# Spreading the condition with TensorE and reordering the first loads of an eight-core decoder trunk

### Which function is being tuned?

```python
def rope_tables(positions, dtype):
    inv_freq = ROPE_THETA ** (-jnp.arange(0, ROT_DIM, 2, dtype=jnp.float32) / ROT_DIM)
    ang = positions.astype(jnp.float32)[..., None] * inv_freq
    return jnp.cos(ang)[:, :, None, :].astype(dtype), jnp.sin(ang)[:, :, None, :].astype(dtype)

cos, sin = rope_tables(positions, x.dtype)
c_act = jax.nn.silu(c)
for l in range(DEPTH):
    mod = (c_act @ ada_w[l] + ada_b[l])[:, None, :]
    sh1, sc1, g1, sh2, sc2, g2 = jnp.split(mod, 6, axis=-1)
    h = rms_norm(x, norm1_w[l]) * (1 + sc1) + sh1
    proj = h @ w_in[l]
    q, k, v, z, gates = jnp.split(proj, [Q_END, K_END, V_END, Z_END], axis=-1)
    ...   # rotary, windowed attention with sinks; spatial gating; merge
    x = x + g1 * (merged @ w_out[l])
    h2 = rms_norm(x, norm2_w[l]) * (1 + sc2) + sh2
    x = x + g2 * conv_ffn(h2, ...)
return rms_norm(x, final_norm_w)
```

### What was edited?

The condition is loaded as one row of 4 KB, first on SyncE's queue; TensorE spreads it over the partitions with two matmuls against a row of ones, into two banks, and ScalarE takes the silu from there, ahead of the squares. The positions come from memory already spread, second on ScalarE's queue. The constants are cut: the three columns of the rotation have a transfer and a semaphore of their own and go ahead of the columns and of the identity, and the row of valid positions goes with the masks, later. `PAIR` is made after the first norm.

```diff
+        COND_BANKS = (2, 6)
...
+            sp.dma_start(COND[0:1, :], cond).then_inc(cond_in, 16)
             for h in range(2):
                 k = slice(h * DT // 2, (h + 1) * DT // 2)
                 sp.dma_start(X[:, k], x[:, k]).then_inc(x_in[h], 16)
-            sp.dma_start(COND[:], cond.to_broadcast([P, D])).then_inc(cond_in, 16)
             load_scale(0)
...
-                    sp.dma_start(CST[:, C_MASK:], consts[:, C_MASK:]).then_inc(masks_in, 16)
+                    sp.dma_start(CST[:, C_VALID:], consts[:, C_VALID:]).then_inc(masks_in, 16)
...
             pe.wait_ge(ones_set, 1)
+            pe.wait_ge(cond_in, 16)
+            for h, bank in enumerate(COND_BANKS):
+                mm(PS[:, bank, :], ONES[0:1, :], COND[0:1, h * HALF:(h + 1) * HALF], start=True, stop=True).then_inc(cond_spread, 1)
...
             act.dma_start(CONDC[:], condc).then_inc(condc_in, 16)
-            act.dma_start(CST[:, 0:C_MASK], consts[:, 0:C_MASK]).then_inc(const_in, 16)
-            act.dma_start(POS[:], positions.to_broadcast([P, COLS_X])).then_inc(pos_in, 16)
+            act.dma_start(POS[:], positions).then_inc(pos_in, 16)
+            act.dma_start(CST[:, C_FREQ:C_VALID], consts[:, C_FREQ:C_VALID]).then_inc(turn_in, 16)
             act.dma_start(COL[:], cols).then_inc(cols_in, 16)
+            act.dma_start(CST[:, 0:C_FREQ], consts[:, 0:C_FREQ]).then_inc(const_in, 16)
             act.wait_ge(condc_in, 16)
             A(CONDC[:], CONDC[:], ACT.Silu).then_inc(condc_ready, 1)
+            for h, bank in enumerate(COND_BANKS):
+                act.wait_ge(cond_spread, h + 1)
+                ins = A(COND[:, h * HALF:(h + 1) * HALF], PS[:, bank, :], ACT.Silu)
+            ins.then_inc(cond_ready, 1)
             for k in range(DT):
-                if k == DT - 2:
-                    act.wait_ge(cond_in, 16)
-                    A(COND[:], COND[:], ACT.Silu).then_inc(cond_ready, 1)
                 squares(0, k)
...
             dve.wait_ge(pos_in, 16)
-            dve.wait_ge(const_in, 16)
+            dve.wait_ge(turn_in, 16)
...
+            dve.wait_ge(cond_ready, 1)
+            first_norm(users[0], users[1])
+            dve.wait_ge(const_in, 16)
             v.tensor_tensor(PAIR[:].rearrange("p (a n) -> p a n", a=2),
...
                             ALU.add).then_inc(pair_ready, 1)
-
-            dve.wait_ge(cond_ready, 1)
-            first_norm(users[0], users[1])
...
-            "positions": pos,
+            "positions": np.ascontiguousarray(np.broadcast_to(pos, (P, COLS_X))),
```

More of the change, by code:

```diff
@@ L475, in trunk_kernel @@
         scale_sum, shift_sum, shift_dots, shift_ready = (sem(n) for n in ("scale_sum", "shift_sum", "shift_dots", "shift_ready"))
-        cond_in, cond_ready, mod_ready = sem("cond_in"), sem("cond_ready"), sem("mod_ready")
+        cond_in, cond_spread, cond_ready, mod_ready = (sem(n) for n in ("cond_in", "cond_spread", "cond_ready", "mod_ready"))
         condc_in, condc_ready = sem("condc_in"), sem("condc_ready")
@@ L490, in trunk_kernel @@
         cv_pre, cv_silu, f_hi, f_ready = sem("cv_pre"), sem("cv_silu"), sem("f_hi"), sem("f_ready")
-        cols_in, const_in, masks_in, pos_in, sinks_in = (
-            sem(n) for n in ("cols_in", "const_in", "masks_in", "pos_in", "sinks_in"))
+        cols_in, const_in, turn_in, masks_in, pos_in, sinks_in = (
+            sem(n) for n in ("cols_in", "const_in", "turn_in", "masks_in", "pos_in", "sinks_in"))
         x_in = [sem(f"x_in{h}") for h in range(2)]
@@ L1297, in norm @@
                 wait_mod(dve, 6 * l + 3 * second)
+                dve.wait_ge(masks_in, 16)
                 shift = mod_cols(l, 3 * second)
```

### What does the profiler show before the change?

One profiled execution on the slowest core, in us unless ns is written; L12 is line 12 of the kernel. 1 busy time (PEld: TensorE's weight loads), 2 busy tenths in 40 slices (PEclk: granted clock), 3 DMA queues, 4 the chain that ended last, 5 costly groups with the idle time before them and its releaser, 6 DMA issues.

```text
span 666.0 us, 13287 instructions; the slowest of 8 cores (653.2 to 666.0 us)
## 1 busy us (share of the span) xinstructions
PE 611.5 (92%) x5574; PEld 562.1 (84%) x5574; DVE 397.2 (60%) x895; ACT 219.8 (33%) x465; POOL 16.8 (3%) x30
## 2 busy tenths in 40 slices
PE   3569999999999998789999979987999999989996
PEld 1468999888899998789999979976998889967773
DVE  1797556788777545788988869873354521241212
ACT  3244321133332100367677455412122321022212
POOL 0000001022000000000000010000000100000000
PEclk9559999999999999889999979996999999989998
DMA  8979999999899999937778799999999999999980
GB/s 220 298 245 308 309 323 334 332 351 301 230 313 340 340 307 348 331 112 248 240 257 284 208 332 341 323 332 339 338 339 328 332 319 318 337 321 345 330 294 17
DMA packets 36539, 197.56 MB, mean 297 GB/s; under 512 B 5248, under 2 KB 5888, under 8 KB 19712
## 3 DMA queue, kind: packets, MB, share of 16 engines
q1 hardware_dynamic: 35904, 196.16, 89.6%
q10 hardware_dynamic: 576, 0.56, 0.5%
HBM read 196.44 MB, written 0.26 MB: 295 GB/s over the span
## 4 chain that ended last, share of the span: by engine, by line
PE 76%; DMA 14%; DVE 5%; issue 2%; ACT 1%; SPq 0%; ACTq 0%; DVEq 0%
PE PS L758 39%; PE PS L738 11%; DMA ADA<-ada 8%; PE PS L739 5%; DMA WS<-weights 4%; PE PS L776 3%; PE PS L792 3%; PE PS L684 3%; DMA POS<-positions 2%; PE PS L898 2%; PE PS L897 2%; PE PS L899 2%; PE PS L711 2%; PE PS L910 2%; PE PS L695 1%
## 5 line engine op out<-in xcount | busy, mean ns | idle before, releaser
L758 PEld LDWEIGHTS PS<-HF,WS 128*64 128x64 f32 (+1 forms) x2164 | 184.1, 163 | 21.4 <-issue 17.8
L758 PE MATMUL PS<-HF,WS 128*64 128x66 f32 (+3 forms) x2164 | 193.7, 267 | 5.0 <-ACT HF L1012 3.1
L1199 DVE CUSTOM_DVE_ANT_0 ADA<-ADA,COND 128x1024 f32<-128x1024 f32 x80 | 96.4, 1225 | 39.4 <-DMA ADA<-ada 38.9
L738 PE MATMUL PS<-H,WH 128*128 128x392 f32 x352 | 104.0, 367 | 4.1 <-DVE H L1313 4.1
L1187 DVE TENSOR_TENSOR WL<-WS,WH 128x2048 fp32r<-128x2048 f32 (+1 forms) x39 | 87.0, 2230 | 5.1 <-ACT WH L958 5.1
L739 PE MATMUL PS<-H,WL 128*128 128x196 f32 x352 | 89.6, 255 | 0.0
L958 ACT ACTIVATE WH<-WS 128x2048 fp32r<-128x2048 f32 (+1 forms) x39 | 72.6, 1868 | 40.8 <-DMA WS<-weights 39.5
L738 PEld LDWEIGHTS PS<-H,WH 128*128 128x128 f32 x352 | 67.1, 191 | 4.6 <-issue 4.6
L739 PEld LDWEIGHTS PS<-H,WL 128*128 128x128 f32 x352 | 68.2, 194 | 0.0
L738 PE MATMUL PS<-FF,WH 128*128 128x388 f32 x176 | 53.7, 375 | 7.3 <-issue 3.9
L1491 DVE SCALAR_TENSOR_TENSOR CV<-PS,COL,CV 128x194 f32<-128x194 f32 (+1 forms) x88 | 24.9, 345 | 50.4 <-ACT CV L1058 50.4
(11 more groups left out here) (165 smaller groups left out, 751.8 us busy)
## 6 DMA issues: line engine op xcount, KB each, us to landing
WS<-weights SPq DMA_DIRECT2D x129, 1024.0 KB, 13.6
ADA<-ada SPq DMA_DIRECT2D x96, 512.0 KB, 14.6
WS<-weights SPq DMA_DIRECT2D x4, 768.0 KB, 13.8
LN<-ln SPq DMA_DIRECT2D x2, 1024.0 KB, 11.1
X<-x SPq DMA_DIRECT2D x2, 648.0 KB, 6.6
MIXW<-mixw SPq DMA_DIRECT2D x2, 512.0 KB, 16.5
MIXB<-mixb SPq DMA_DIRECT2D x1, 784.0 KB, 18.1
CST<-consts SPq DMA_DIRECT2D x1, 768.0 KB, 19.1
```

The costliest lines, as they stand in the source:

```text
L738: mm(dst, WH[:, w, k, wc], x2, start=done + k == 0, stop=False)
L758: ins = mm(PS[p0:p0 + width, 2 * u.slot + j, 0:n], WS[w_slot[b]][:, k, c:c + width], src[:, done + k, c0:c0 + n], start=done + k == 0, sto ...
L1199: v.tensor_tensor_reduce(tile, tile, COND[:], 1.0, 0.0, ALU.mult, ALU.add, accum_out=ADA_SUM[:, n:n + 1]).then_inc(ada_sum, 1)
```

### How fast was the old version?

| what | value |
|---|---|
| time, median of 3 runs | 665.57 us (664.62 to 666.56) |
| the profiled execution's own time | 667.9 us, span of its slowest core 666.0 us |
| spans of the 8 cores | 653.2 to 666.0 us |
| TensorE matmul busy | 611.5 us (92% of the span) |
| VectorE, ScalarE busy | 397.2 us, 219.8 us |
| DMA moved | 197.56 MB, mean 297 GB/s |

### Did it help?

Change in run time: -0.44%.

The changed kernel took 663.13 us, the kernel before beside it 664.57 us (medians of 12 runs each); the ratio is 0.9956, 95% interval 0.9938 to 0.9974. So it is faster by 0.44%, about 2.9 us (0.0044 x 664.57). The ratio leaves out disturbed executions, which both medians contain; the 2.9 us are therefore taken from it.

The account below looks back on a forecast made before the run. The prediction took the start to be bound by arrivals and VectorE's order, not TensorE. 2.5 us for bytes plus 1 us for the queue fed earlier gave 665.57 - 3.5 = 662.1 us, range 659.5 to 665.3 us.

Parts of the forecast that it names:

- The term for the bytes: At the start: half a megabyte less to transfer gives 2.5 us at the 206 GB/s of the first 15 us.
- The term for the queue fed earlier: At the start, transfer queue: 1 us added to the gain because the queue is fed earlier.
- The step that failed: At the start: arrivals and VectorE's order bind; VectorE waits for positions until 15.0 us; first dot about 4 us earlier.
- the sum of the terms: Reload, low half, issue of block 1 and its arrival move 3.5 us forward: 2.5 us for bytes plus 1 us.
- The case in which the kernel was to lose about 2 us: At the start: angles still wait, squares push the root past the third dot; 667.5 us; slower by over 0.3%: 0.07.
- The squares behind the silu: In the slower case, before the third dot: squares, now behind the silu, push the root past that dot.
- That the gain is kept: After the start: TensorE is busy all the time from 60 to 120 us, so the start's gain should be kept.

### Why was the prediction right in its time, and what carried it?

**Main cause.** The change gained 0.44% (2.9 us) because the first tiles and weights arrive earlier, and more evenly on the eight cores. Two things bring that about. The first is that about 670 KB fewer cross before them: 508 KB of the condition, and 162 KB of the row of valid positions, which goes with the masks now (ScalarE's early transfer of constants was 227.5 KB and is 1.5 and 64 KB). On average over the cores the second block of weights (block 1) is issued at 37.76 us in place of 40.78 us, 3.0 us earlier. With 512 KB of unrelated data put back into the changed kernel, block 1 went back by 2.35 us to 40.11 us, and the ratio to the kernel before was 0.9988 (0.9971 to 1.0006) in place of 0.9956 (0.9938 to 0.9974).

The second is that one row read again for every partition slows one core of two, and the time is that of the slowest core. Before, core 1 moved 171 GB/s from 8 to 16 us beside 362 GB/s on core 0; after, 315 and 304. With the positions alone of the changed kernel read from one row again, the ratio was 0.9965 (0.9949 to 0.9981) and gaps of 3.0 to 4.1 us between neighbours came back on three pairs of cores. That this costs time is shown by the kernel before with its condition stored as 128 rows, so that the same 512 KB cross at the same place but no longer from one row: its ratio was 0.9970 (0.9956 to 0.9984), the average span of a core stayed (662.0 us for 661.7 us), and that of the slowest core fell from 667.5 to 665.7 us. Each of the two effects is worth about 0.3% where it was tried alone; they are not a sum, and how the 0.44% divides between them is open.

The Trainium skill, page HBM Reference, section Specifications (TRN2), says that the two cores of an HBM domain share its bandwidth, about 716 GB/s. The traces fit with that as far as they go: of cores 0 and 1 the one lost what the other gained, and over 29 executions of the kernel before the spans of cores 0 and 1, 2 and 3, 4 and 5, 6 and 7 moved against each other (correlations of -0.49 to -0.63). The sum of the two rates was 533 GB/s before and 619 GB/s after, both below that figure; why the sum rose is not shown.

**The time.** Forecast was 662.1 us, 3.5 us off the 665.57 us of the first three runs. Measured were 2.9 us off. The forecast of the direction and of the size held.

**The term for the bytes** (2.5 us: half a megabyte at the 206 GB/s of the slowest core's first 15 us) held in size: with 512 KB put back, block 1 is issued 2.35 us later, averaged over the cores. The rate in it was that of a late core; cores 0, 2 and 4 of the kernel before moved 256 to 273 GB/s in the same 15 us, which would have given about 2 us.

**The term for the queue fed earlier** (1 us, since VectorE frees the ring slots sooner) held roughly: with VectorE's first dot put 4.1 us back, block 1 came 0.74 us later. In the time that 0.74 us could not be seen: the ratio was 0.9946 (0.9927 to 0.9965).

**The step that failed** is the first of the prediction: that VectorE's wait for the positions and its late first dot bound the start, so that a first dot 4 us earlier was the root of the gain. It was drawn from the chain of one core. The first dot did come 3.9 us earlier on average (14.67 us for 18.58 us), but that head start is almost worthless: with VectorE held back so that the first dot came at 18.76 us, the gain stayed whole, a ratio of 0.9946 (0.9927 to 0.9965). The dots wait for tiles anyway. In the changed kernel core 1 waits 2.59 us for its third tile; with VectorE held back that wait is gone, and the reload of a ring slot, issued 4.04 us later on that core, landed only 0.65 us later. Starts as late as those of cores 1, 3 and 5 of the kernel before (21.5 to 22.3 us) were not tried; the latest was 19.93 us. The chain of waits counted VectorE's late start as part of the path, and did not show that the transfers behind it would have set the pace almost as late without it.

**What the forecast did not see at all** is the difference between cores. The chain was that of core 7, a late one, and its issue at 43.30 us is that of the block behind block 1, which was issued at 42.82 us. Of the eight chains of the kernel before, up to 100 us, only this one runs on through a long load of weights (12.18 us); the others go from the reload through VectorE's dots and norm, so that the start of block 1 marks how late a core is and is not itself what binds it. Cores 0, 2 and 4 of the kernel before issued block 1 at 37.0 to 37.8 us, as early as the changed kernel does; they gained nothing, and core 2 came 1.5 us later. Cores 1, 3, 5 and 7 gained 5.1 to 6.9 us. The average of 3.0 us is near the sum of the terms, but the sum mixed the rate of a late core with a cost that is an average, and held no term for evenness: in part the right number was luck. The sum also left out the 162 KB of the valid positions, which leave the front as well. The late cores lost clock too: from 40 to 60 us the granted clock of the kernel before averaged 0.60 to 0.62 on cores 1, 3 and 5, and 0.87 to 0.96 on cores 0, 2 and 4; in the changed kernel it was 0.74 to 0.89 on all eight. From 40 to 50 us cores 1, 3 and 5 of the kernel before stood at 0.50, the lower of the clock's two levels (1.2 GHz), and core 0 averaged 0.93; in the 20 us before that TensorE had been busy for 11.0 us on core 1 and for 12.5 us on core 0. The windows of cores 0 and then 1 of the kernel before:

```profile
40.00:60.00 20.00, 16.44 (x106) 14.94 (x105) 17.46 (x32) 12.12 (x18) 0.00 (x0) 0.96 1.01 357
...
40.00:60.00 20.00, 18.41 (x81) 17.16 (x80) 16.92 (x41) 13.00 (x21) 0.00 (x0) 0.60 0.76 254
```

How much of the time the lower clock cost was not separated.

**The details of the arrivals.** The condition was forecast spread at about 9 us; its silu ended at 6.67 us, since the 4 KB row was there for TensorE at 2.28 us. The angles were forecast done near 13 us and were done at about 15 us on core 0, because the 1.5 KB of rotation columns landed 9.89 us after issue. The case in which the kernel was to lose about 2 us began with such a late transfer of the three columns. It came, and did not lose: with VectorE held back another 4 us the time did not rise either. The squares behind the silu did no harm either: the root was taken at 17.99 us, before the third dot at 19.38 us.

**That the gain is kept,** since TensorE is busy from 60 to 120 us, held on average. The reciprocal of the second norm starts 3.3 us earlier (275.13 us for 278.46 us), and the spans end 3.6 us earlier (656.6 us for 660.2 us, means of eight cores). On the slowest core less of the 5.3 us between the latest issues of block 1 (43.91 and 38.64 us) is left: 4.0 us in the spans of the traced executions (666.0 and 662.0), 2.9 us in the timed ones. One place can be seen. In the changed kernel core 0, the slowest, was 4.5 us behind core 3 at the reciprocal of the second norm (277.02 and 272.55 us) and lost more between 350 and 400 us, where TensorE stood for 5.4 us and the granted clock averaged 0.93, while core 3 ran at 1.00. Windows of core 0 and then of core 3:

```profile
350.00:400.00 50.00, 44.54 (x292) 44.13 (x291) 38.49 (x50) 27.35 (x35) 0.95 (x2) 0.93 0.90 284
...
350.00:400.00 50.00, 48.63 (x334) 48.03 (x334) 42.50 (x55) 29.29 (x34) 0.90 (x2) 1.00 0.92 305
```

ScalarE of core 0 waited 16.9 us for weights there, that of core 3 10.7 us. Core 3 has a like stretch at 0.93 later, from 400 to 452 us. Which core pays when, and so which is the slowest, is left open.

The Trainium skill, page DMA: Bandwidth & Descriptors, section Queues, rings and completion order, describes each DMA engine as serving its rings with work in turn, changing at packet boundaries. Core 1 before agrees: from 8 to 16 us ScalarE's queue had 44.1% of the engines' time for 0.34 MB and SyncE's 47.5% for 1.03 MB, nearly equal shares for unequal bytes. That the slow transfers on the small queue cost the large one its time is argued from this, not tried by itself.

### What carries over to other kernels?

At a start that waits for arrivals, count the bytes ahead of the first needed tile before counting engine waits: 512 KB cost 2.35 us at the next weight block, while 4 us of VectorE, up to a first dot at 19.93 us, cost 0.74 us there and nothing measurable in the end. Compare all cores before trusting the chain of one: the slowest was late for a reason that half of the others did not have, and evening them out gained 0.3% with not one byte less. A row that all partitions need can come once and be spread by TensorE, or come from memory already spread where it is small. With both done the slow stretch was gone; with the condition alone changed core 1 still moved 206 GB/s beside 331 on core 0 from 8 to 16 us, and with the positions and constants alone core 0 moved 236 beside 329 on core 1.

### What did the runs show of the hardware that was not expected?

- Reading one row of memory for all 128 partitions, on eight cores at once, lets one core of two fall back: 153 to 176 GB/s on cores 1, 3 and 5 from 8 to 16 us, and 362 to 376 GB/s on cores 0, 2 and 4. With no such read (the changed kernel) all eight were at 303 to 324 GB/s. Which core of two falls back changes between executions: the longer span was the odd core's in 64 of 116 pairs.
- With 512 KB from 128 rows in place of one, and the positions still read from one row, the average issue of block 1 stayed (40.99 us for 40.78 us), the spread over the cores shrank from 6.9 to 3.0 us, and the time fell by 0.30%.
- A transfer of 1.5 KB took 9.9 us to land behind 162 KB on the same queue, one of 4 KB at the head of a queue about 1.5 us. One of 4 KB at the head of ScalarE's queue took 1.6 to 1.9 us over the eight cores of the changed kernel, and 4.5 to 6.8 us over those of the kernel before, where nothing stood ahead of it either. So the size did not decide, and neither did the place in its own queue alone; what else did is open.
